# Mixing, memory attention and routing of a decoder layer as one pipeline over single tiles, with the merged activations laid out by tile

## What was changed

- `mergedS` becomes `[NT, 128, KC * 128]`: for each tile of 128 tokens, a row of 4 KB for each partition. Stage D reads a tile in one piece per partition. Stage C stores two column blocks at a time (8 stores of 1 MB instead of 16 of 0.5 MB), in pieces of 512 bytes, and waits for them at its end. Half of the load of `mem` moves from stage C to stage M.
- Stage D works on single tiles. Mixing runs two tiles ahead of memory attention (`LEAD`), and the second transpose and the logits of a tile come in the next step. Mixing, the attention output, the output projection, the second transpose, the logits and the counts take turns in three PSUM banks (`M`), counted by one pair of semaphores in one static order. VectorE reads and adds by 512 columns.
- x is loaded into the buffer of h (five of them); most other intermediates have one buffer instead of two. Loads run three tiles ahead.
- The square roots with a reciprocal become Ln and Exp of -0.5 times. The second norm's factor is applied to the logits instead of to h; the bf16 copy for the experts is made by ScalarE instead of GpSimd.
- Routing is done for four tiles at once instead of two, cut in four parts that are spread over four steps.
- Casts: four for each tile, gated on the attention output of that tile.

```diff
-        self.mergedS = self.dscratch("mergedS", [128, KC, T], BF16)
+        self.mergedS = self.dscratch("mergedS", [NT, 128, KC * 128], BF16)
...
 # stage_c, SyncE
-            for j in range(KC):
-                sp.wait_ge(merged, 4 * (j + 1))
-                sp.dma_start(out=self.mergedS[:, j, :], in_=mg[j % 2][:]).then_inc(mg_stored[j % 2], 16)
+            for jp in range(KC // 2):
+                sp.wait_ge(merged, 8 * (jp + 1))
+                sp.dma_start(out=self.mergedS.rearrange("a p (k t) -> p a k t", t=128)[:, :, 2 * jp:2 * jp + 2, :],
+                             in_=mg[jp % 2][:]).then_inc(mg_stored[jp % 2], 16)
+            for b in range(2):
+                sp.wait_ge(mg_stored[b], 16 * KC // 4)
...
 # stage_d
-        PA = self.pss(les, "PA", 2, [128, D])
+        M = self.pss(les, "PM", 3, [128, 512])
+        TB = self.pss(les, "PT", 2, [128, 1024], BF16)
+        Q = self.ps(les, "PQ", [128, 512])
+        S = self.ps(les, "PS", [128, XH * MEM])
...
+        order = [('mix', t, cg) for cg in range(4) for t in range(LEAD)]
+        for i in range(NT + 1):
+            a = i + LEAD
+            order += [('mix', a, 0), ('mix', a, 1)] if a < NT else []
+            order += [('tr', i - 1, c) for c in range(4)] if i > 0 else []
+            order += [('mix', a, 2)] if a < NT else []
+            order += [('lg', i - 1, 0)] if i > 0 else []
+            order += [('o', i, 0)] + [('xo', i, c) for c in range(4)] if i < NT else []
+            order += [('mix', a, 3)] if a < NT else []
+            order += [('cnt', i // R - 1, 0)] if i % R == R - 1 and i > R else []
...
+        def m_begin(*key):
+
+            if place[key] >= 3:
+                pe.wait_ge(m_free, place[key] - 2)
+            return bank(*key)
...
-            for pi in range(NT // 2):
-                self.precast(8 if pi < NT // 2 - 1 else 6 * NPRE, pe_mix, 2 * pi + 1)
+            for i in range(NT):
+                self.precast(4 if i < NT - 1 else 6 * NPRE, m_full, done('o', i, 0))
...
-            if tt >= 2:
-                sp.wait_ge(pe_mix, tt - 1)
-            sp.dma_start(out=mgt[li][:], in_=self.mergedS[:, :, ts_]).then_inc(mgt_loaded[li], 16)
-            if tt >= 2:
-                sp.wait_ge(v_h, tt - 1)
-            sp.dma_start(out=xt[li][:], in_=I['x'][ts_, :]).then_inc(xt_loaded[li], 16)
+        def sp_mgt(t):
+            if t >= NG3:
+                sp.wait_ge(m_full, done('mix', t - NG3, 3))
+            sp.dma_start(out=mgt[t % NG3][:].rearrange("p k t -> p (k t)"), in_=self.mergedS[t]).then_inc(mgt_loaded[t % NG3], 16)
+
+        def sp_x(t):
+            if t >= NH:
+                u = t - NH
+                sp.wait_ge(m_full, done('tr', u, 3))
+                sp.wait_ge(a_n2, 4 * u + 4)
+                sp.wait_ge(h2_stored[u % NH], 16 * (u // NH + 1))
+            sp.dma_start(out=h[t % NH][:], in_=I['x'][t * 128:(t + 1) * 128, :]).then_inc(x_loaded[t % NH], 16)
...
         def pe_prog():
-            for pi in range(NT // 2):
-                for part in (pe_mix_prog, pe_tr1_prog, pe_q_prog, pe_qt_prog, pe_s_prog, pe_pt_prog, pe_o_prog, pe_xo_prog, pe_tr2_prog, pe_rt_prog):
-                    part(2 * pi, 0)
-                    part(2 * pi + 1, 1)
-                if pi > 0:
-                    pe_count_prog(pi - 1)
-            pe_count_prog(NT // 2 - 1)
+            for cg in range(4):
+                for t in range(LEAD):
+                    pe_mix(t, cg)
+            pe_tr1_prog(0)
+            for i in range(NT + 1):
+                a = i + LEAD
+                if i < NT:
+                    pe_q_prog(i)
+                if a < NT:
+                    pe_mix(a, 0)
+                    pe_mix(a, 1, 0, 8)
+                if i < NT:
+                    pe_qt_prog(i)
+                if a < NT:
+                    pe_mix(a, 1, 8, KC)
+                if i < NT:
+                    pe_s_prog(i)
+                if i > 0:
+                    pe_tr2_prog(i - 1)
+                if a < NT:
+                    pe_mix(a, 2)
+                if i < NT:
+                    pe_pt_prog(i)
+                if i > 0:
+                    pe_rt_prog(i - 1)
+                if i < NT:
+                    pe_o_prog(i)
+                if i + 1 < NT:
+                    pe_tr1_prog(i + 1)
+                if i < NT:
+                    pe_xo_prog(i)
+                if a < NT:
+                    pe_mix(a, 3)
+                if i % R == R - 1 and i > R:
+                    pe_count_prog(i // R - 1)
+            pe_count_prog(NB4 - 1)
```

More of the change, by code:

```diff
@@ L415, in pe_prog @@
                     i.then_inc(m_pe, 1)
+        sp_prog()
         pool_prog()
@@ L1047, in pool_prog, with pool_scatter @@
             pool.wait_ge(self.s_tab_init, 16)
-            for pi in range(NT // 2):
-                self.precast(8 if pi < NT // 2 - 1 else 6 * NPRE, pe_mix, 2 * pi + 1)
[L1050 to L1053, removed]
-                if pi > 0:
[L1055 to L1060, removed]
+            for i in range(NT):
+                self.precast(4 if i < NT - 1 else 6 * NPRE, m_full, done('o', i, 0))
+                if i >= R + R - 1 and i % R == R - 1:
+                    pool_scatter(i // R - 1)
+            pool_scatter(NB4 - 1)
+        def pool_scatter(b):
+            pool.wait_ge(v_rt, N_RT * (b + 1))
+            for tt in range(R * b, R * b + R):
                 for k in range(2):
@@ L1075, in sp_prog @@
         def sp_prog():
[L1076 to L1079, removed]
+            for t in range(3):
+                sp_mgt(t)
+                sp_x(t)
             sp.dma_start(out=wrt[:], in_=I['w_rt'].rearrange("p (k c) -> p k c", k=KC)).then_inc(wrt_loaded, 16)
[L1081 to L1089, removed]
+            for i in range(NT + 1):
+                if i + 3 < NT:
+                    sp_mgt(i + 3)
+                    sp_x(i + 3)
+                if i > 0:
+                    sp_hn(i - 1)
+                if i < NT:
+                    sp.wait_ge(m_free, done('xo', i, 3))
+                    sp.dma_start(out=self.h2S[i * 128:(i + 1) * 128, :], in_=h[i % NH][:]).then_inc(h2_stored[i % NH], 16)
@@ L1090, in sp_prog @@
+            for b in range(NH):
+                sp.wait_ge(h2_stored[b], 16 * len(range(b, NT, NH)))
             for b in range(2):
-                sp.wait_ge(h2_stored[b], 16 * NT // 2)
                 sp.wait_ge(hn_stored[b], 16 * NT // 2)
[L1094 to L1105, removed]
-                    pe.wait_ge(wmix_loaded[cg], 16)
[L1107 to L1110, removed]
@@ L1112, in pe_tr1_prog, with pe_mix @@
-        def pe_tr1_prog(tt, li):
-            pe.wait_ge(a_norm, 3 * tt + 3)
-            for kc in range(KC):
[L1115 to L1120, removed]
-                pe.wait_ge(wxq_loaded, 16)
-            for kc in range(KC):
-                m = pe.matmul(P2[li], hn1T[li][:, kc, :], wxq[:, kc, :], start=(kc == 0), stop=(kc == KC - 1))
+        def pe_mix(t, cg, lo=0, hi=KC):
+            if lo == 0:
+                if cg == 0:
+                    pe.wait_ge(mgt_loaded[t % NG3], 16 * (t // NG3 + 1))
+                if t == 0:
+                    pe.wait_ge(wmix_loaded[cg], 16)
+                m_begin('mix', t, cg)
+            out = bank('mix', t, cg)
+            for kc in range(lo, hi):
+                m = pe.matmul(out[:], mgt[t % NG3][:, kc, :], wmix[cg][:, kc, :], start=(kc == 0), stop=(kc == KC - 1))
+            if hi == KC:
+                m.then_inc(m_full, 1)
@@ new lines, in pe_tr1_prog, with pe_q_prog @@
+        def pe_tr1_prog(t):
+            pe.wait_ge(a_n1, 4 * t + 4)
+            for half in range(2):
+                if t > 0:
+                    pe.wait_ge(a_qxT if half == 0 else a_pxT, t)
+                for k in range(8):
+                    kc = 8 * half + k
+                    m = pe.transpose(TB[half][:, k * 128:(k + 1) * 128], xs[:, kc * 128:(kc + 1) * 128], self.ident_bf[:])
+                m.then_inc(pe_tr1, 1)
+        def pe_q_prog(t):
+            pe.wait_ge(v_hn1T, 2 * t + 2)
+            if t == 0:
+                pe.wait_ge(wxq_loaded, 16)
+            else:
+                pe.wait_ge(v_q, 3 * t - 1)
+            for kc in range(KC):
+                m = pe.matmul(Q[:], hn1T[:, kc, :], wxq[:, kc, :], start=(kc == 0), stop=(kc == KC - 1))
@@ L1170, in pe_rt_prog @@
-        def pe_rt_prog(tt, li):
-            pe.wait_ge(v_hn2T, tt + 1)
-            if tt == 0:
-                pe.wait_ge(wrt_loaded, 16)
-            for kc in range(KC):
-                m = pe.matmul(P2[li][:, 0:36], hn2T[li][:, kc, :], wrt[:, kc, :], start=(kc == 0), stop=(kc == KC - 1))
-            m.then_inc(pe_rt, 1)
-        def pe_count_prog(pi):
-            pe.wait_ge(v_rt, N_RT * pi + S_MB)
+                    m = pe.matmul(out[:], oxT[:, hh, :], wxo[:, hh, cg * 512:(cg + 1) * 512], start=(hh == 0), stop=(hh == XH - 1))
@@ new lines, in pe_xo_prog, with pe_tr2_prog, pe_rt_prog @@
+                m.then_inc(m_full, 1)
```

(188 more changed lines are left out.)

337 lines of the change are left out of this document (147 added, 190 removed).

## The computation

```python
xn = rms_norm(h, norm_mix_g)
g = sigmoid(gl.reshape(B, T, 2, D))                  # gl: part of xn @ w_in
merged = g[:, :, 0] * y_conv + g[:, :, 1] * y_attn
h = h + merged @ w_mix_out                           # 2048 x 2048
# memory attention: 4 heads of 128, 256 memory rows
hn = rms_norm(h, norm_x_g)
q = rms_norm((hn @ w_xq).reshape(B, T, 4, 128), xq_norm_g)
p = softmax(q @ k.T * 128 ** -0.5)                   # k, v from mem
h = h + (p @ v) @ w_xo
# routing: one of 4 groups, then the top 2 of its 8 experts
xt = rms_norm(h, norm_moe_g)
lg, le = xt @ w_router_group + b, xt @ w_router_expert + b
...
h = h + gate[0] * expert(idx0, xt) + gate[1] * expert(idx1, xt)
```

## Where the time went without the edit

| | |
|---|---|
| timed runs, median | 4141.39 us |
| profiled execution, span of its slowest core (core 5) | 4250.8 us |
| the same execution, span of its fastest core (core 3) | 4143.6 us |
| TensorE busy, slowest core | 2982.3 us (70%) |
| VectorE, ScalarE, GpSimd busy | 1125.8, 875.7, 578.1 us |
| chain of work that ended last: PE, DMA, SyncE's queue | 53%, 19%, 12% of the span |
| stage C, by the trace | about 1260 to 1900 us |
| stage D, by the trace | about 1949 to 3155 us |

### Its profile

The page is one execution under the profiler, slowest core; times in us unless marked ns, Lnnn a source line. Parts: engine busy times, 40 slices in busy tenths (PEclk is TensorE's granted clock), DMA queues, the critical chain, the costliest instruction groups (busy, mean ns, idle before and its releaser), DMA issues.

```text
span 4250.8 us, 42739 instructions; the slowest of 8 cores (4143.6 to 4250.8 us)
## 1 busy us (share of the span) xinstructions
PE 2982.3 (70%) x14855; PEld 1463.5 (34%) x14855; DVE 1125.8 (26%) x1478; ACT 875.7 (21%) x1687; POOL 578.1 (14%) x654
## 2 busy tenths in 40 slices
PE   4999996885578999992565336543628898888820
PEld 3343442432234444441233224331413444444410
DVE  6110104235531111111232223222322233232234
ACT  5000004455530111111221122112201121111100
POOL 0000000012221121210001000110021222221221
PEclk9788888986679999995777667666758999999965
DMA  8778780659999999997866696668638878978878
GB/s 213 89 89 96 88 94 0 95 85 109 109 118 139 120 134 120 133 125 131 131 120 98 107 128 78 109 107 123 73 105 280 279 248 288 322 278 287 293 272 281
DMA packets 114232, 647.56 MB, mean 152 GB/s; under 512 B 56663, under 2 KB 56791, under 8 KB 88032
## 3 DMA queue, kind: packets, MB, share of 16 engines
q0 software_dynamic: 54912, 499.25, 67.7%
q1 hardware_dynamic: 59120, 145.56, 10.3%
HBM read 1024.29 MB, written 284.97 MB: 308 GB/s over the span
## 4 chain that ended last, share of the span: by engine, by line
PE 53%; DMA 19%; SPq 12%; ACT 6%; DVE 4%; issue 3%; another core or an unknown queue 2%; DVEq 0%; POOL 0%; ACTq 0%; POOLq 0%
SPq L1073 12%; DMA s_wgu<-wguB,s_widx 10%; PE p_psC L473 6%; PE p_PA L1108 6%; PE p_psG L912 5%; PE p_psG L907 5%; PE p_psGt L1634 4%; PE p_psUp L1634 4%; PE p_psA L459 3%; PE p_psB L464 3%; DMA y<-s_htH 3%; PE p_psQ L649 3%; ACT s_P L802 3%; PE p_psYa L920 2%; PE p_psYc L917 2%
## 5 line engine op out<-in xcount | busy, mean ns | idle before, releaser
L1634 PE MATMUL p_psGt<-s_wgu,s_XeT 128*128 x1008 | 265.1, 423 | 115.1 <-DMA s_wgu<-wguB,s_widx 109.4
L1108 PE MATMUL p_PA<-s_wmix,s_mgt 128*128 128x512 bf16 x1024 | 240.9, 401 | 96.3 <-DMA s_mgt<-mergedS 81.7
L1167 PE MATMUL p_PA<-s_cst,s_hD 128*128 128x128 f32 x256 | 51.3, 384 | 339.4 <-ACT s_hD L1232 339.4
L473 PE MATMUL p_psC<-s_u,s_diag 128*128 128x512 bf16 x992 | 258.9, 432 | 14.8 <-DVE s_u L503 14.8
L912 PE MATMUL p_psG<-s_xnT,s_wr 128*128 128x512 bf16 x1024 | 233.4, 381 | 14.2 <-DMA s_wr<-w_ring 14.2
L907 PE MATMUL p_psG<-s_xnT,s_wr 128*128 128x512 bf16 x1024 | 233.1, 381 | 1.6 <-DVEq L90 1.6
L1649 PE MATMUL p_psY<-s_wdn,s_actT 128*128 x1008 | 227.8, 379 | 3.7 <-DMA s_wdn<-wdnB,s_widx 2.5
L1634 PE MATMUL p_psUp<-s_wgu,s_XeT 128*128 x1008 | 227.8, 379 | 0.0
L1634 PEld LDWEIGHTS p_psGt<-s_wgu,s_XeT 128*128 128x128 bf16 x1008 | 106.3, 107 | 249.9 <-issue 168.0
L1717 DVE TENSOR_TENSOR s_hact<-p_psUp,s_sg 128x512 bf16<-128x512 f32 x63 | 43.5, 691 | 560.7 <-PE p_psUp L1634 560.7
L938 DVE TENSOR_TENSOR s_s<-p_psYc,s_s 128x512 f32<-128x512 f32 x64 | 44.2, 691 | 527.6 <-PE p_psYc L917 527.6
(11 more groups left out here) (291 smaller groups left out, 4169.2 us busy)
## 6 DMA issues: line engine op xcount, KB each, us to landing
wguB<-w_gu POOLq DMA_DIRECT2D x128, 1024.0 KB, 28.7
wdnB<-w_dn POOLq DMA_DIRECT2D x64, 1024.0 KB, 24.1
s_wr<-w_ring POOLq DMA_DIRECT2D x82, 512.0 KB, 9.1
ysS<-s_ye SPq DMA_DIRECT2D x63, 512.0 KB
s_xtA<-x SPq DMA_DIRECT2D x16, 1024.0 KB, 8.3
s_xtD<-x SPq DMA_DIRECT2D x16, 1024.0 KB, 85.2
h2S<-s_hD SPq DMA_DIRECT2D x16, 1024.0 KB, 10.7
s_htH<-h2S SPq DMA_DIRECT2D x16, 1024.0 KB, 7.9
```

Of the source, the lines that this page charges most:

```text
L473: m = pe.matmul(psC[nb][:], diag[:, k, :], u[:, c, n * 512 + k:n * 512 + k + 512], start=(k == 0), stop=(k == CW - 1))
L1108: m = pe.matmul(PA[li][:, cg * 512:(cg + 1) * 512], mgt[li][:, kc, :], wmix[cg][:, kc, :], start=(kc == 0), stop=(kc == KC - 1))
L1634: m = pe.matmul(ps[:], XeT[i % 2][:, kc, :], wgu8[:, bass.ds(off + 2 * (kc * 2 * DE + o), 2 * DE)].bitcast(BF16), start=(kc == 0), stop=(k ...
```

## Expected

DMA was taken to bound stage D: 634 + 100 = 735 us, plus 30 of tail, 765 instead of 1125. Gain 360 + 20 - 35 = 345 us, so about 3796 us, range 3710 to 3900.

## On the chip

Faster: a run takes 4.0% less time than it did.

The changed kernel is faster: it takes 0.960 of the time of the kernel before, with a 95% interval of 0.953 to 0.967. The profiled execution took 3957.22 us, with a span of 3956.1 us on its slowest core. I had forecast 3796 us.

A forecast was written before the change was run, and what follows sets the result against it.

The forecast's parts named there:

- The main cause of the gain: Stage D: TensorE and DMA engines, which took turns, would overlap; 765 instead of 1125 us, a gain of 360.
- the price of the loads and stores: Stage D, hardware queue: 158 us of DMA time, less about 60 us for small packets, entered as 100 us.
- The tail and the gaps: End of stage D: 30 us of tail for the last scatter, added to the 735 us of DMA work.
- The DMA engines set the end of D: Stage D ends at the larger of two: DMA work of 735 us against TensorE's 577 us.
- Small pieces as the reason for the old wait: Stage D: a mergedS tile's 2,048 pieces of 256 bytes creep between cast packets; about 80 us wait per pair.
- The start of D: Start of stage D: TensorE's 81.5 us wait needs only the first quarter of mixing weights; perhaps 20 us back.
- The stores of the merging stage: Merging stage before D: stores become 2,048 pieces of 512 bytes in two buffers; 35 us of stalls charged.
- The way to the other side: Stage D: exposed small operations, 75 us per tile, merging stalls another 80 us; about 4290 us; chance of slower 0.03.
- The sum: Whole kernel: 360 us from D plus 20 at its start, less 35 in the merging stage, makes 345 us.

## Afterwards

### Why the gain came and why it was half of what was forecast

**The main cause of the gain.** The stage that mixes, attends to the memory and routes (D) used to alternate between TensorE and the DMA engines; with mixing two tiles ahead and the loads three, they work at the same time. The DMA share in the loop of D rose from 0.69 to 0.90 and D fell from 1227 to 999 us on one core whose whole time fell from 4143.6 to 3927.9 us. With the new pipeline on the old layout the kernel took 0.970 of the time before, with both 0.960, with the new layout alone 0.997 (0.993 to 1.002). What the smaller changes to D (the square roots, the routing by four tiles, the casts by four) give of this no run separates.

**The step that failed: the price of the loads and stores.** The forecast for the loop of D was 634 us of casts and weights, 100 us of loads and stores, and 30 us of tail, together about 765 us (the terms add up to 764). Measured on core 3 were 641, 213 and 95 us (the last is time with the DMA engines idle), together 949. The 100 us came from 158 us, read while the engines took turns, less an estimate of 60 us for the small packets. The 60 us did not exist: with rows of 4 KB and nothing else changed in D, the loads and stores took 187 us of DMA time on core 3 instead of 154, and the casts less, so that all DMA time of D stayed as it was (845 us on the mean of the eight cores, 838 before, for the same 128 MB). And the 158 us did not stay what they were: with loads, stores and casts running at once it was 213 us on core 3. All DMA time of D rose to 891 us on the mean of the eight cores. The loads and stores make 113 of the missing 184 us in the loop.

**The tail and the gaps.** I allowed 30 us in which the DMA engines would not work, a tail for the last scatter; it was 95 us, 0.10 of 949. By the DMA share in slices some 40 of them lie at the end, after the tiles, and the rest between the loads. That is 65 us more.

**The DMA engines set the end of D: right, and shown for the most part.** With all casts of D held back to its end, a step of one tile took 31.3 us instead of the 59 that 949 us over 16 tiles make, and the casts alone then wrote 110.5 GB/s at a DMA share of 1.0. The parts, 588 us of casts, 43 of weights and 213 of loads and stores, make 844 us of the 949. With 20 of the 62 casts moved to earlier stages, D fell by 147 us and the kernel took 3841 and 3879 us in two runs, where the changed one took 3957 and 3995. That is 7.4 us for each cast moved, where one cast alone takes 9.5, so it is the main limit and not the only one. With the same casts released one at a time D changed by 16 us only on core 3 and not on the mean of the eight cores. The Trainium skill, page "DMA: Bandwidth & Descriptors", section "Specifications", puts the share of one core in the memory's bandwidth at about 358 GB/s. By that, the casts are near it: 110.5 GB/s written and, as the source is float32, an estimated twice that read make 332 GB/s, 93% of it. Whether memory or the DMA engines themselves set the 110.5 GB/s no run here shows.

**Small pieces as the reason for the old wait: wrong in the loop, right at its start.** The prediction said that a tile's load is 2,048 pieces of 256 bytes and creeps between the packets of the casts. With rows of 4 KB and nothing else changed in D, its landing fell from 87.7 to 61.2 us and that of x from 88.7 to 68.4, but the store of h went from 10.6 to 39.6 us, and the kernel's time did not change. What made the transfers wait was the burst of eight casts, 8.4 MB at 9.05 us per MB, 76 us; the load of x, in large pieces, was as late before as that of the small ones, 88.7 beside 87.7 us. At the start of D, beside the loads of the weights, the pieces did count: there the first tiles of core 3 landed in 82.7 us before and in 25.4 us with rows of 4 KB.

**The start of D: the gain came, for another reason.** I allowed 20 us, since mixing needs only the first quarter of its weights. The wait went from 82.6 to 50.0 us. But with the new pipeline on the old layout it was still 82.3 us, a wait for the merged activations, and with rows of 4 KB but D's pairs kept it was 46.8 us, for the mixing weights. So the rows of 4 KB brought this part, by letting the activations come before the weights.

**The stores of the merging stage: a cost that did not come.** I charged 35 us for stores in 512-byte pieces beside full DMA engines. A store of 1 MB did take 65 us to land there on core 3 and 46 us on core 1 (11.7 us for 0.5 MB before), but it had the 83 us of the next two column blocks for it. D begins at 1862 us instead of 1859.

**The way to the other side.** It was that the kernel gets slower because single buffers and three shared banks expose the chain of small operations, at 75 us per tile. Without casts a tile takes 31.3 us, so they do not.

**The sum.** The forecast gain in D was 380 us, start included, and 228 came. The difference of 152 is 113 for loads and stores, 65 for idle DMA time and 7 for casts, less 13 for the better start and less 19 because the loop before was 1144 us on this core and not the 1125 of the core that the forecast was read from (together 153, by rounding). Of the 35 us charged to the merging stage 3 came. The kernel as a whole gained some 166 us of the 345 forecast, and core 3 216 us: the slowest core sets the time, the cores of the changed kernel lie 67 to 86 us apart where those of the kernel before lie 24 to 68, and core 3 took 4143.6 us in the execution read here, out of 4086 to 4153 us in others.

### What to carry to other kernels

When two resources take turns in a stage, the floor after overlapping them is not the sum of their shares as read before: the same 128 MB took 838 us of DMA time in the kernel before and 891 us when all of it ran at once, and a queue's share also shifts between queues when only the shape of its pieces changes. Do not take a saving off such a share without a run that shows it. Ask first what fills the DMA engines and whether it can go elsewhere: moving 20 of the casts to stages where the DMA share was 0.0 to 0.76 took the changed kernel from 3957 and 3995 us to 3841 and 3879, with three edited lines. A wait behind a burst was not cured here by making the waiting transfer better shaped; it moved to another transfer that meets the burst.

### What the runs showed of the hardware

- Casts from float32 to bf16, DRAM to DRAM, on all eight cores at once: 110.5 GB/s written on core 3, steady over 560 us at a DMA share of 1.0, and 108 to 111 GB/s on the others.
- Beside such casts a load of 1 MB (x) took 69.0 us to land in the changed kernel, and 7.5 us in the same program with the casts held back.
- DMA time of the 47 to 49 MB of loads and stores in the loop of D, on core 3: 154 us in the kernel before, 187 us with rows of 4 KB in place of its 256-byte pieces, 167 us in the changed kernel with no casts beside them, 213 us with the casts, 259 us with the casts and 256-byte pieces.
- Over the whole of D, mean of the eight cores, the same 128 MB (loads and stores + casts and weights): 163 + 675 us before, 196 + 649 with rows of 4 KB, 222 + 669 in the changed kernel, 253 + 660 with the new pipeline and 256-byte pieces. The Trainium skill, page "DMA: Bandwidth & Descriptors", section "Specifications", says that transfers need at least 512 bytes for line rate. By that, the trace agrees in direction under the new pipeline (913 us in all against 891) and does not in the kernel before (838 against 845 with the large rows).
